# A first stage that makes filter taps by matmul, tables exponentiated once, and modulation slabs in attention

### Which function is being tuned?

```python
def hyena_filters(L, f1_w, f1_b, f1_freq, f2_w, f2_b, f2_freq, f3_w):
    z, t = hyena_position_features(L)
    h = jnp.sin(f1_freq * (z @ f1_w + f1_b))
    h = jnp.sin(f2_freq * (h @ f2_w + f2_b))
    k = (h @ f3_w).reshape(L, HY_DIRS, HY_ORDER, HY_WIDTH)
    k = k * decay[:, None, None, :]          # decay = exp(-t * deltas)
    return k / (jnp.sum(jnp.abs(k), axis=0, keepdims=True) + 1e-6)

def two_sided_fft_conv(z, kf, kb):
    filt = jnp.concatenate([kf, jnp.zeros_like(kf[:1]), kb[:0:-1]], axis=0)
    ...                                      # irfft(rfft(z) * rfft(filt))

def neighbourhood_attention(q, k, v, k_ctx, v_ctx, rel_bias):
    ...
    s_nb = q . k * scale + bias, masked to the neighbourhood
    s_ctx = q . k_ctx * scale
    p = softmax(concatenate([s_nb, s_ctx]))  # one softmax
    return p_nb @ v + p_ctx @ v_ctx

def trunk_layer(x, cond, ...):
    shift1, scale1, gate1, shift2, scale2, gate2 = split(silu(cond) @ w_mod + b_mod)
    h = rms_norm(x, norm1_g) * (1.0 + scale1) + shift1
    u = h @ w_in                             # pooling, Hyena and attention parts
    y = concatenate([pool_mixer, hyena_mixer, attend]) @ w_out
    x = x + gate1 * y
    h = rms_norm(x, norm2_g) * (1.0 + scale2) + shift2
    return x + gate2 * (square(relu(h @ w_up)) @ w_down)
```

### What does the change do?

Filters: kd is kept for two half chunks only, long enough for its absolute value to be summed. The third filter weights are then divided by the sums (wad: sum and difference of the directions), and each tap chunk is made anew as a matmul of h2 with wad and a product with the decay; zc and wb mend the first position. Layer 1's kd and its norm run inside layer 0's transform, and the difference taps inside the transforms of both. The first norm runs inside layer 1's transform and the two barriers around it are gone. Tables: the 16 bias tables are exponentiated once and stored to DRAM (etab), those of layer 0 in the first stage, those of layer 1 in layer 0's MLP; attention loads them finished. Modulation: only 8 of 24 slabs stay in the first stage and in the MLP; 10 are used in the first and 6 in the second attention stage, there in three buffers and one. Smaller moves: the sine layers in halves, khat stores of two parts in one transfer, other PSUM banks in pooling.

```diff
+    def table_load(ebt, l, h):
+        n = len(ebt)
+        if h >= n:
+            act.wait_ge(*at(f"etst{h % n}", l, h - n))
+        act.dma_start(out=ebt[h % n][:, :], in_=bias_d[l, h]).then_inc(*dsig(f"etld{h % n}", l, h))
+
+    def table_exp(ebt, l, h):
+        n = len(ebt)
+        act.wait_ge(*at(f"etld{h % n}", l, h))
+        act.activation(out=ebt[h % n][:, :], in_=ebt[h % n][:, :], func=AF.Exp).then_inc(*sig("ebx", l, h))
+        act.wait_ge(*at("ebx", l, h))
+        act.dma_start(out=etab[l, h], in_=ebt[h % n][:, :]).then_inc(*dsig(f"etst{h % n}", l, h))
...
+        def pe_tap(l, which, t):
+
+            n = which * 16 + t
+            if n == 0:
+                pe.wait_ge(*at("wad", l))
+                pe.wait_ge(*at("zc", l))
+                pe.wait_ge(*at("kd", l, 15, 1))
+            if n >= 2:
+                pe.wait_ge(*at("tap", l, *divmod(n - 2, 16)))
+            m = pe.matmul(BANK[n % 2], lhsT=h2[layer_rows(l), t * 128:(t + 1) * 128], rhs=wad[layer_rows(l), which, :],
+                          start=True, stop=(t >= 8))
+            if t < 8:
+                m = pe.matmul(BANK[n % 2], lhsT=zc[layer_rows(l), which * 2 + (t > 0), :], rhs=wb[layer_rows(l), :],
+                              start=False, stop=True)
+            m.then_inc(*sig("tapmm", l, which, t))
...
             pe_kdnorm(0, 15)
-            for sl in range(4, 8):
+            for sl in range(2):
                 pe_slab(slabs, 0, sl)
+            for t in range(16):
+                pe_tap(0, 0, t)
+            nd = nk = 0
             for q in range(16):
                 pe_transform(0, q)
-                if q < 16:
-                    pe_kd(1, q)
-                    if q >= 1:
-                        pe_kdnorm(1, q - 1)
-                if q % 2:
-                    pe_slab(slabs, 0, 8 + q // 2)
-            pe_kdnorm(1, 15)
+                if 1 <= q <= 6:
+                    pe_slab(slabs, 0, 1 + q)
+                for _ in range(6 if q < 3 else 0):
+                    if nd < 16:
+                        pe_tap(0, 1, nd)
+                        nd += 1
+                if q >= 3:
+                    for _ in range(3 if q % 3 == 0 else 2):
+                        if nk < 16:
+                            pe_kd(1, nk)
+                            if nk >= 1:
+                                pe_kdnorm(1, nk - 1)
+                            nk += 1
+                            if nk == 16:
+                                pe_kdnorm(1, 15)
+            for t in range(16):
+                pe_tap(1, 0, t)
+            nd = 0
             for q in range(16):
                 pe_transform(1, q)
-                if q % 2:
-                    pe_slab(slabs, 0, 16 + q // 2)
+                for _ in range(5):
+                    if nd < 16:
+                        pe_tap(1, 1, nd)
+                        nd += 1
+                if q >= 7 and (q - 7) % 4 == 0:
+                    N.pe_sum((q - 7) // 4, by)
+            N.pe_sum(3, by)
 
...
-            act.wait_ge(*at("kd", l, t, 1))
-            if l * 16 + t >= 2:
-                act.wait_ge(*at("kdnorm", *divmod(l * 16 + t - 2, 16)))
-            act.activation(out=absk[t % 2][:, :], in_=kd[:, t, :], func=AF.Abs).then_inc(*sig("absk", l, t))
+            for cb in range(2):
+                act.wait_ge(*at("kd", l, t, cb))
+                if l * 16 + t >= 2:
+                    act.wait_ge(*at("kdnorm", *divmod(l * 16 + t - 2, 16)))
+                act.activation(out=absk[t % 2][:, cb * 512:(cb + 1) * 512], in_=kdt[cb][:, :], func=AF.Abs).then_inc(
+                    *sig("absk", l, t, cb))
 
...
+            act.wait_ge(*at("sine", 1, 1))
+            table_load(ebt, 0, 0)
+            table_load(ebt, 0, 1)
             for t in range(16):
                 act_absk(0, t)
-            act.wait_ge(*at("rnf", "rnf", 0))
-            act.copy(out=rn[:, :], in_=rnf[:, :]).then_inc(*sig("rn", 0))
+                if t % 5 == 4:
+                    table_exp(ebt, 0, t // 5)
+                    if t // 5 >= 1:
+                        table_load(ebt, 0, t // 5 + 1)
+            nk = 0
             for q in range(16):
                 act_evict(0, q)
-                act_absk(1, q)
-            act.wait_ge(*at("rnf", "rnf", 1))
-            act.copy(out=rn[:, :], in_=rnf[:, :]).then_inc(*sig("rn", 1))
+                if q >= 3:
+                    for _ in range(3 if q % 3 == 0 else 2):
+                        if nk < 16:
+                            act_absk(1, nk)
+                            nk += 1
+                if q % 3 == 1 and q < 15:
+                    h = 3 + q // 3
+                    table_exp(ebt, 0, h)
+                    if h + 1 < 8:
+                        table_load(ebt, 0, h + 1)
+            for i in range(2):
+                act.wait_ge(*at(f"etst{i}", 0, 6 + i))
+            act.wait_ge(*at("kdnorm", 1, 15))
+            act.wait_ge(*at("tapmm", 1, 0, 7))
+            for k in range(8):
+                act.wait_ge(*at(f"xin{k % 4}", k))
             for q in range(16):
                 act_evict(1, q)
+                b, x = divmod(q, 4)
+                if q == 0:
+                    act.wait_ge(*at("wad", 1))
+                if q == 2:
+                    act.wait_ge(*at("tapmm", 1, 1, 7))
+                if q >= 2:
+                    N.act_square((q - 2) // 4, 2 * ((q - 2) % 4))
+                if q >= 8 and q % 4 == 0:
+                    N.act_rstd((q - 8) // 4)
+                if q >= 8:
+                    for k in (2 * (q % 4), 2 * (q % 4) + 1):
+                        N.act_shift((q - 8) // 4, k)
+            for x in (2, 3):
+                N.act_square(3, 2 * x)
+            for b in (2, 3):
+                N.act_rstd(b)
+                for k in range(8):
...
         def dve_kd(l, t):
-            dcy = decay[:, t, :]
-            dcy_b = bass.AP(tensor=dcy.tensor, offset=dcy.offset, ap=[[dcy.ap[0][0], 128], [0, 2], [1, 256]])
-            if t == 0:
+            if t == 0 and l == 0:
                 dve.wait_ge(*at("decay"))
-                dve.wait_ge(*at("sine", 1))
+                dve.wait_ge(*at("wrap", "wrapped", 1, 1))
+                dve.wait_ge(*at("sinemm", 0, 3))
             for cb in range(2):
                 dve.wait_ge(*at("kdmm", l, t, cb))
-                dve.tensor_tensor(out=kd[:, t, cb * 512:(cb + 1) * 512].rearrange("p (h c) -> p h c", h=2),
-                                  in0=kd_bank(l, t, cb).rearrange("p (h c) -> p h c", h=2), in1=dcy_b,
-                                  op=ALU.mult).then_inc(*sig("kd", l, t, cb))
-
-        def dve_rn(l):
+                if l * 16 + t >= 1:
+                    dve.wait_ge(*at("absk", *divmod(l * 16 + t - 1, 16), cb))
+                dve.tensor_tensor(out=kdt[cb][:, :].rearrange("p (h c) -> p h c", h=2),
+                                  in0=kd_bank(l, t, cb).rearrange("p (h c) -> p h c", h=2),
+                                  in1=decay_at(t), op=ALU.mult).then_inc(*sig("kd", l, t, cb))
+
+        def dve_weights(l):
+            rr = layer_rows(l)
             dve.wait_ge(*at("kdnorm", l, 15))
             for cb in range(2):
                 m = dve.tensor_scalar(out=rnf[:, cb * 512:(cb + 1) * 512], in0=BANK[2 + cb], scalar1=1e-6,
                                       scalar2=None, op0=ALU.add)
             m.then_inc(*sig("rnf", "rsum", l))
             dve.wait_ge(*at("rnf", "rsum", l))
-            dve.reciprocal(out=rnf[:, :], in_=rnf[:, :]).then_inc(*sig("rnf", "rnf", l))
-
-        def dve_scale(l):
-            dve.wait_ge(*at("rn", l))
-            for t in range(16):
-                if t < 8:
-                    dve.tensor_tensor(out=kd[:, t, 0:512], in0=kd[:, t, 0:512], in1=rn[:, 0:512], op=ALU.mult)
-                    m = dve.scalar_tensor_tensor(out=kd[:, t, 512:1024], in0=kd[:, t, 512:1024], scalar=sm(C_TAU0 + t),
-                                                 in1=rn[:, 512:1024], op0=ALU.mult, op1=ALU.mult)
-                else:
-                    m = dve.tensor_tensor(out=kd[:, t, :], in0=kd[:, t, :], in1=rn[:, :], op=ALU.mult)
-                m.then_inc(*sig("kdsc", l, t))
-
-        def dve_taps(l, which):
-            dst, op = (a_t, ALU.add) if which == "a" else (d_t, ALU.subtract)
-            dve.wait_ge(*at("kdsc", l, 15))
+            dve.reciprocal(out=rnf[rr, :], in_=rnf[rr, :]).then_inc(*sig("rnf", "rnf", l))
+            dve.wait_ge(*at("rnf", "rnf", l))
+            dve.tensor_tensor(out=rnf[rr, :], in0=w3[rr, :], in1=rnf[rr, :], op=ALU.mult).then_inc(*sig("rnf", "wu", l))
+            dve.wait_ge(*at("rnf", "wu", l))
             if l == 1:
-                dve.wait_ge(*at("eomm", 0, 7 if which == "a" else 15, 1))
-            for t in range(16):
-                m = dve.tensor_tensor(out=dst[:, t, :], in0=kd[:, t, 0:512], in1=kd[:, t, 512:1024], op=op)
-            m.then_inc(*sig("taps", which, l))
+                dve.wait_ge(*at("tapmm", 0, 1, 15))
```

(129 more changed lines are left out.)

571 lines of the change are left out of this document (291 added, 280 removed).

### What does the profiler show before the change?

The page is one execution under the profiler, slowest core; times in us unless marked ns, Lnnn a source line. Parts: engine busy times, 40 slices in busy tenths (PEclk is TensorE's granted clock), DMA queues, the critical chain, the costliest instruction groups (busy, mean ns, idle before and its releaser), DMA issues.

```text
span 2555.0 us, 37446 instructions; the slowest of 8 cores (2526.6 to 2555.0 us)
## 1 busy us (share of the span) xinstructions
PE 2075.9 (81%) x12368; PEld 1047.9 (41%) x12368; DVE 1021.1 (40%) x1689; ACT 936.0 (37%) x1496; POOL 765.4 (30%) x762
## 2 busy tenths in 40 slices
PE   4594658787757788999999797878477799999999
PEld 1232244444344433444444264444244344444444
DVE  4734153535545833213031524445476551312213
ACT  2241367878411026120203648687301054021120
POOL 0252406060034512342614042320154305143240
PEclk8697878888878899999999898989788899999999
DMA  9696725041253560745450044130553420322313
GB/s 223 90 213 155 173 51 126 33 121 38 39 171 107 169 91 9 99 67 75 68 73 1 1 105 99 57 91 15 136 182 94 116 34 8 59 33 34 50 17 132
DMA packets 204305, 220.91 MB, mean 86 GB/s; under 512 B 11670, under 2 KB 161463, under 8 KB 202679
## 3 DMA queue, kind: packets, MB, share of 16 engines
q0 software_dynamic: 105056, 75.32, 21.5%
q1 hardware_dynamic: 99064, 143.21, 17.5%
HBM read 251.85 MB, written 41.94 MB: 115 GB/s over the span
## 4 chain that ended last, share of the span: by engine, by line
PE 68%; ACT 8%; issue 8%; DVE 6%; DMA 5%; SPq 3%; POOL 1%; POOLq 1%; ACTq 0%; DVEq 0%
PE ps L1542 17%; PE ps L1527 16%; PE ps L813 5%; PE ps L1158 3%; PE ps L1514 3%; PE ps L387 3%; PE ps L1274 3%; SPq L211 2%; PE ps L828 2%; PE ps L1305 2%; PE ps L969 2%; ACT hT L664 2%; PE ps L954 2%; ACT PTc L1037 2%; ACT PT L1044 2%
## 5 line engine op out<-in xcount | busy, mean ns | idle before, releaser
L1527 PE MATMUL ps<-hT,wr 128*128 128x512 bf16 x2048 | 449.7, 382 | 17.6 <-ACT rl L1570 17.6
L1598 DVE SCALAR_TENSOR_TENSOR xT<-ps,modv,xT 128x512 f32<-128x512 f32 x256 | 192.1, 751 | 668.6 <-PE ps L1542 668.6
L1542 PE MATMUL ps<-yT,wr 128*128 128x512 bf16 x2048 | 445.3, 379 | 0.0
L1570 ACT ACTIVATE rl<-ps 128x512 bf16<-128x512 f32 x256 | 152.4, 597 | 612.8 <-PE ps L1527 602.3
L1636 POOL TENSOR_TENSOR yT<-rl 128x512 bf16<-128x512 bf16 x256 | 265.1, 1038 | 327.4 <-ACT rl L1570 327.2
L1527 PEld LDWEIGHTS ps<-hT,wr 128*128 128x128 bf16 x2048 | 200.3, 98 | 260.5 <-issue 24.9
L1542 PEld LDWEIGHTS ps<-yT,wr 128*128 128x128 bf16 x2048 | 199.4, 98 | 238.9
L1068 DVE TENSOR_TENSOR PT<-PT,ebt 128x576 bf16<-128x576 bf16 (+7 forms) x256 | 112.4, 448 | 133.9 <-ACT PT L1044 131.9
L1044 ACT ACTIVATE PT<-ps 128x576 bf16<-128x576 f32 (+7 forms) x256 | 157.8, 639 | 9.2 <-PE ps L969 6.3
L969 PE MATMUL ps<-yT,KTz 128*128 128x512 bf16 (+1 forms) x448 | 120.1, 348 | 46.4 <-ACT PT L1044 45.4
L813 PE MATMUL ps<-hT,wnext 128*128 128x512 bf16 x512 | 126.3, 391 | 6.7 <-ACTq L223 4.6
(11 more groups left out here) (166 smaller groups left out, 2914.9 us busy)
## 6 DMA issues: line engine op xcount, KB each, us to landing
fr<-fwdE SPq DMA_DIRECT2D x64, 256.0 KB, 4.6
kb<-khat SPq DMA_DIRECT2D x64, 256.0 KB, 3.9
fr<-invE SPq DMA_DIRECT2D x64, 256.0 KB, 4.2
wr<-w_up POOLq DMA_DIRECT2D x16, 1024.0 KB, 10.5
wr<-w_down POOLq DMA_DIRECT2D x16, 1024.0 KB, 8.8
ebt<-biasbank SPq DMA_DIRECT2D x16, 960.0 KB, 4.7
slab<-w_mod POOLq DMA_DIRECT2D x24, 512.0 KB, 10.3
oddt<-oddt SPq DMA_DIRECT2D x24, 512.0 KB, 8.8
```

What stands on the lines that cost most here:

```text
L1527: m = pe.matmul(BANK[n % 4], lhsT=ring[r % 4][:, k, (fc % 4) * 128:(fc % 4 + 1) * 128], rhs=hT[:, k, blk(b)], start=(k == 0), stop=(k == 7))
L1542: m = pe.matmul(BANK[n % 4], lhsT=ring[r % 4][:, fc, (dc % 4) * 128:(dc % 4 + 1) * 128], rhs=actT[:, fc, blk(b)], start=(fc == 0), stop=(f ...
L1570: act.activation(out=rl[n % 2][:, :], in_=BANK[n % 4], func=AF.Relu).then_inc(*sig("rl", l, fg, n))
L1598: dve.scalar_tensor_tensor(out=xT[:, dc, blk(b)], in0=BANK[n % 4], scalar=modv[:, l, 40 + dc:41 + dc], in1=xT[:, dc, blk(b)], op0=ALU.mult ...
```

### How long did it take before?

| | before |
|---|---|
| median of 3 runs | 2559.0 us (2555.96 to 2563.93) |
| profiled execution | 2556.6 us, span of its slowest core 2555.0 us |
| TensorE matmul, busy | 2075.9 us (81%) |
| TensorE weight load, busy | 1047.9 us (41%) |
| VectorE, busy | 1021.1 us (40%) |
| ScalarE, busy | 936.0 us (37%) |
| GpSimd, busy | 765.4 us (30%) |
| span by core | 2526.6 to 2555.0 us |
| mean granted TensorE clock by core | 0.902 to 0.912 |

### What was expected?

The prediction took the kernel to be bound by stages with different limits, three of which change: first stage and first norm 35, attention 28, layer 0's MLP 17, sum 80, so 2559 - 80 = 2479 us, range 2440 to 2520.

### What happened to the run time?

The edit hardly moved the run time (-0.37%).

The changed kernel takes 2549.9 us against 2558.1 us, medians of 20 runs each; the ratio is 0.9963 with an interval of 0.9952 to 0.9975. That is faster by about 9.5 us. 80 us had been forecast, and 2549.9 lies outside the forecast range of 2440 to 2520. A few runs of both kernels were disturbed and are left out of the ratio.

A forecast was written before the change was run, and what follows sets the result against it.

The forecast's parts named there:

- The attention step: Attention, both layers: 41 us of exponentials leave ScalarE, TensorE takes 9 us of slabs per layer; 28 us net gain.
- case for the other side: Both transforms stretch 60 us more than charged by taps, kd chunks and table transfers, attention returns nothing: 2575 us; slower 0.04.
- The first stage: From the start to pooling, with the first norm: 3 + 15 - 38 + 55 = 35 us gained.
- taps and kd chunks: First stage: 16 d taps per layer and kd chunks pass VectorE and ScalarE between transforms, TensorE waits; 38 us charged.
- sums to layer 0's transform: First stage: layer 0's weights take 11 to 12 us and its taps 13 us in this gap, 3 us less.
- layer 1's norm made during the transform: First stage: layer 1's norm and weights run during the transform, leaving some 13 of 28 us, 15 less.
- the stretch from the second transform on: First stage, second transform to pooling: fewer slab loads, first norm mostly inside, two stage ends gone; 135 us becomes 80.
- the bunched work: First stage: d taps and bunched kd chunks between transforms while TensorE waits, charged 38 us over both layers.
- the cost of the rebuilt filters: First stage: each tap is a matmul and a VectorE product of about 0.685 us; bunched work charged 38 us.
- The MLP step: MLP of layer 0: TensorE loses 16 slabs, 9 us, and some waits for weights, 8 us more; 17 us gained.

### Why was the prediction wrong?

**The main cause.** The change gives most of its gain back by waiting for transfers inside in-order queues, and in the first stage also by the exponentials put into such a queue. The prediction had no term for either. In attention TensorE waits for modulation slabs: with the same slab products but without their transfers the two attention stages of a layer took 237.6 and 235.9 us in layers 0 and 1, in place of 263.3 and 258.4, and the kernel went from a ratio of 0.9963 to 0.9778. In the first stage ScalarE waits for and works on bias tables: without them pooling began at 309.5 us in place of 338.9, and the ratio was 0.9867. Together these are 0.0185 + 0.0096 of the time before, each uncertain by 0.003 to 0.005, which would leave a ratio of 0.968 and about 2477 us. That sum was not run as one kernel. The nearest one that was run, without tables in the first stage and with each slab buffer of attention loaded only once, took 2502.3 us. All of these leave necessary work out, so they say what the waits and the tables cost and not what a complete kernel would reach.

That 2477 lies close to the forecast of 2479 is luck: by stages and without the waits, attention gives 44 us where 28 had been forecast, the first stage 39 where it was 35, and the MLP 6 where it was 17. (These stages add up to 89 us and the ratios to 81; the rest lies within the noise of both.)

**The attention step failed.** The prediction took 41 us of exponentials out of ScalarE, charged TensorE 0.55 us for each slab added, and left 28 us net. (By its own terms, 41 us, another 13.5 us for the first table of each stage, and 18 us for the slabs, the sum is 37; it went down to 28 because TensorE would become nearly as tight.) The exponentials did go: where the scores of layer 0's second attention stage are made, ScalarE's busy time fell from 64.9 to 53.5 us. The gain was even mis-sized to the low side: without transfers the two layers' attention falls by 44 us against the time before (259.2 + 258.4 to 237.6 + 235.9). And the products are cheaper than the 9 us charged for a layer: attention with 16 of them took 3.0 us more than attention without any, a difference that one profiled execution of each kernel hardly resolves. What had no term at all was whether a slab is there when TensorE's queue comes to it. In the second attention stage one buffer is refilled behind its own product, and in both stages the first slab is issued behind the weight prefetch. TensorE waited 21.3 us for slabs in layer 0's attention and 19.1 us in layer 1's, as the mean of all cores. So attention gained 0.0 us in layer 1 and lost 4.1 in layer 0. The prediction's case for the other side also had attention return nothing, but by TensorE's work and not by its waits.

Without the transfers 25.7 and 22.5 us come back, a little more than the waits. The rest is TensorE's busy time, 5.5 and 5.0 us less for the same instructions: its mean granted clock over these stages, as a share of full speed, was 0.885 and 0.901 with the waits, and 0.933 and 0.938 without them. Loading each buffer once brought back only 4.4 us in layer 0 and 9.8 us in layer 1, since TensorE still waited 19.5 and 11.3 us for the first slabs. In layer 0 it is thus the late first load that costs nearly everything; in layer 1 repeated refills and the late first load weigh about alike.

**The first stage: one term missing, the others off both ways.** The prediction expected 35 us and 9.6 came. The tables were not in the sum for this stage at all: the prediction charged taps and kd chunks, and mentioned table transfers only in its case for the other side. They cost 29.4 us. About half of that, 14.5, comes back when only the eight exponentials of 3.4 us are left out, and 14.9 stays with the transfers and the waits for them. Both count because of where they stand: in the in-order ScalarE queue they make the absolute values of layer 0's chunks wait for a table that nobody needs before attention. TensorE waited 20.3 us for these absolute values between 40 and 95 us.

Without the tables the stage gives 39.0 us (348.5 to 309.5), near the forecast, but its parts differ from it. On the slowest core of each kernel (37.4 us in all) they are:

| part of the first stage, us less than before | forecast | without tables | changed kernel |
|---|---|---|---|
| start to the end of layer 0's sums | 0 | 7.9 | -12.5 |
| sums to layer 0's transform | 3 | 1.3 | 1.3 |
| layer 0's transform to pooling | 32 | 28.2 | 18.9 |

The forecast's 32 is 15 for layer 1's norm made during the transform and 55 for the stretch from the second transform on, less 38 for the bunched work. Measured without tables, the first transform's stretch is 12.7 us longer and that from the second transform to pooling 40.8 us shorter. The 7.9 us ahead of the sums, 5 of them from sine layers that end earlier, had no term, and make up for the others. So the cost of the rebuilt filters was judged within a few us, and that the total comes so close is partly luck. Against the kernel without tables, the changed kernel loses 20.4 us up to the sums and 10.7 us in the first transform's stretch.

**The tables' transfers are slower there.** A load of 960 KB took 4.7 us at the median in the kernel before, issued by SyncE; as a load on ScalarE's queue it took 9.6 us over the whole changed kernel. The page's transfers, first of the kernel before, then of the kernel after (out<-in, queue, KB each, median us to landing):

```profile
ebt<-biasbank SPq DMA_DIRECT2D x16, 960.0 KB, 4.7
```

```profile
slab<-w_mod POOLq DMA_DIRECT2D x40, 512.0 KB, 11.5
...
ebx<-biasbank ACTq DMA_DIRECT2D x16, 960.0 KB, 9.6
etab<-ebx ACTq DMA_DIRECT2D x16, 960.0 KB, 7.2
```

The same list of the kernel after for its first 345 us:

```profile
ebx<-biasbank ACTq DMA_DIRECT2D x8, 960.0 KB, 11.6
etab<-ebx ACTq DMA_DIRECT2D x8, 960.0 KB, 8.3
...
slab<-w_mod POOLq DMA_DIRECT2D x8, 512.0 KB, 41.4
```

The Trainium skill, page "DMA: Bandwidth & Descriptors", section "Issuing engines are not separate DMA queues", states that transfers issued by ScalarE, SyncE and GpSimd run on the same 16 DMA engines and interleave. The times here fit that: a third issuing queue brought no transfer in faster (11.6 us in the first stage, where slabs, inputs and filters are also on their way, against 4.7). No run changes the queue alone, so how much of the difference is the traffic beside it stays open.

**The MLP step was too large.** 17 us were forecast, 9 for the products of 16 slabs and 8 for waits. All cores show the same 6.0 us (492.8 to 486.8), 0.38 us for each slab. The 8 us of waits were not TensorE's to give back: the product group of the slabs had no idle time ahead of it in the kernel before. The exponentials of layer 1's tables hide in this MLP as forecast: it is 6.0 us shorter with them in it. They may not be free for what shares the transfers with them: with all 24 slabs in that MLP again it took 502.6 us, 9.8 more than before the change, and TensorE waited 9.3 us for a slab.

**What was right.** The direction, the cost of the rebuilt filters within a few us once the tables are away, and the reading that attention was limited by ScalarE's exponentials: with them gone and no slabs in the way layer 1's attention took 232.9 us, 25.5 less than with them.

### What carries over to other kernels?

When work moves into an in-order queue, ask of each piece first whether its data is there when the queue comes to it, and what stands behind it; its busy time may be the small part (about 3 us for the products, against 22.5 us that came back without their transfers). Look at the first load of a stage as well as at the refills: here it cost as much or more.

A task that nobody needs for 200 us, such as a table for a later stage, should not stand in a queue between small results that other engines wait for. The same eight tables cost 29.4 us in the first stage, while the MLP that took over the other eight still became 6.0 us shorter. Whether the first stage's tables could be placed without cost by issuing their transfers well ahead was not tried.

When an engine's load falls by 11 us in a stage and the stage keeps its length, look at the chain of waits in that stage before you look at the other engines' busy times, and then at the engine's own idle time: the chain held 36.4 us of slab transfers where TensorE had waited 10.2 us for them.

### What did the runs show of the hardware that was not expected?

Slab products of 16 weight loads with one column each cost less than their busy time tells. 24 slabs are busy for 13.1 us of loads (0.55 us each), but taking 16 of them out of the MLP gave 6.0 us on every core (0.38 each). In the kernel before, the 16 products of a slab in the MLP start 25 ns apart, 0.40 us for a slab, though each of them is recorded as 163 ns long; the next matmul can thus begin while the last of them is still counted as busy. Between the scores 16 of them lengthened a layer's attention by 3.0 us (235.9 against 232.9), which one execution of each kernel shows to be below the 8.7 us of busy time but does not fix more closely.

The same matmuls of attention kept TensorE busy for 204.8 and 203.1 us at a mean granted clock of 0.885 and 0.901 where it also waited about 20 us for slabs, and for 199.3 and 198.1 us at 0.933 and 0.938 where it did not. So somewhat more came back than the waits: 25.7 and 22.5 us for 21.3 and 19.1.

The transfer of a slab of 512 KB took 41.4 us from issue to landing at the median where eight were issued at once at the start of the kernel, and 11.5 us over all 40 of the first stage and of attention.
